# Expert weights in 2 MB transfers with runs of 4096 bytes, four slots in place of eight

## The chip, the cores and the metric

The kernel runs on one core of one Trainium2 chip, as one program. The metric is the device time of one execution in microseconds; the number compared is the median over several runs. TensorE (PE) multiplies, VectorE (DVE) and ScalarE (ACT) prepare operands, GpSimd (POOL) and SyncE (SP) mostly issue transfers. SP, ACT and POOL each have a DMA queue of their own, and all three queues are served by the same 16 DMA engines.

## The reference, cut to what matters

Two batches of 256 tokens run through two encoder layers with shared weights. The channel mixer of the second layer is a mixture of eight SwiGLU experts, of which each token uses two:

```python
def swiglu(x, w_g, w_u, w_d):
    return (jax.nn.silu(x @ w_g) * (x @ w_u)) @ w_d
...
def moe_swiglu(x, w_router, b_router, w_g, w_u, w_d):
    logits = (x @ w_router).astype(jnp.float32) + b_router.astype(jnp.float32)
    top_v, top_i = lax.top_k(logits, TOP_K)
    top_w = jax.nn.softmax(top_v, axis=-1)
    ...
    for e in range(N_EXPERTS):
        y = y + combine[..., e:e + 1] * swiglu(x, w_g[e], w_u[e], w_d[e])
    return y
```

The model width is 1024, the width of one expert 1408, everything is float32. One expert has two matrices of 1024 x 1408 (gate and up) and one of 1408 x 1024 (down), 17.3 MB together.

## The kernel before

**The work.** The first 1040 us are the two token mixers and the dense layer. Then the router picks the experts, and the tokens are sorted by expert into *items* of at most 128 rows; with these inputs there are 11 items. One loop turn handles one item and needs the whole 17.3 MB of its expert's weights.

**The order around the loop.** POOL scatters all token rows to `item_rows` in DRAM: eight indirect transfers (L1272) of 128 rows with 4096 bytes each, all of which count up the semaphore `scattered`. Item 0's own rows are gathered by PE without the scatter (`sel_mm`, L1540). In turn 0, ACT waits for `scattered` (L782) before it issues the load of item 1's rows (`load_rows`, L729), and DVE waits for it (L1119) before it starts `residual_base`, eight steps on `X` that it does in turn 0 only (L1123, L1125).

**One item on the engines.** The weights are cut into 17 *pieces* of 128 x 2048 values (`PIECES`): 0 to 10 are gate and up columns, 11 to 13 and 14 to 16 the two halves of down. 15 of them (`SPLIT`, counted by `o`) are multiplied as a high and a low part: ACT writes `ewhi` (`e_split`, L717), DVE writes `ewlo` as the difference (`e_low`, L1045), and PE does three products for each 128 rows (L1593 to L1595), 12 matmuls of 512 columns a piece. Both have three buffers (`ESPL`). Pieces 13 and 16 go to PE as they are, from `eplain` (L1601). After every second piece ACT takes a tanh of the bank (L753), DVE makes the hidden block (L1131, L1135), PE turns it (`hidden_features`, L1572), and ACT and DVE split it again (L760, L1140). Every engine has its instructions in one fixed order. So what stands behind ACT's wait for the scatter is the split of piece 6, and behind that the rest of the turn.

**The loads.** SP issues one transfer for each piece (L460). Split piece `o` goes to slot `o % 8` of a ring: six slots of 8 KB a partition in `eraw`, two in `erawx`, whose space is free only when `sel_mm` is done. A slot is free when DVE has made the low part of what it held (`e_lo`). In DRAM, a weight column block is 128 partitions of 4096 contiguous bytes (`tiles_by_column`). A piece takes half of each such row, four columns at a time, so its transfer has 512 runs of 2048 bytes; only piece 10 (two columns, whole rows) has 256 runs of 4096. SP loads item `j + 1`'s first three pieces before the turn of the loop.

Of the kernel before, what the change touches and what calls it, by code (L numbers as in the profile page):

```python
# [25 lines left out]
F32 = mybir.dt.float32  # L26
# [5 lines left out]
ACT = mybir.ActivationFunctionType  # L32
AX = mybir.AxisListType

P = 128
# [4 lines left out]
D = 1024  # L40
KD = D // P
# [9 lines left out]
FET = FE // P  # L51
# [22 lines left out]
PIECES = [("gu", b, 4 * kh, 4) for b in range(5) for kh in range(2)] + [("gu", 5, 0, 8)]  # L74
PIECES += [("dn", h, k0, kn) for h in range(2) for k0, kn in ((0, 4), (4, 4), (8, 3))]
NPC = len(PIECES)
F_SPLIT = 8
SPLIT = [p for p in range(NPC) if p not in (13, 16)]
NSP = len(SPLIT)
RAWP = [p for p in range(NPC) if p not in SPLIT]  # L80
ERING, EMAIN, ESPL = 8, 6, 3
EW = 2048
N_BLK = 6
LOADS = [len([o for o in range(NSP) if o % ERING == s]) for s in range(ERING)]

C_ID, C_BLK, C_MEAN, C_ONE, C_TRI = 0, 128, 256, 384, 512
# [52 lines left out]
def build_trunk(nc, x0, x1, dense_w, expert_gu, expert_dn, consts, slots, vecs, mix, lnrow, wr, br, xd, yd, y0, y1):  # L140
    ctx = ExitStack()
    with ctx:
# [6 lines left out]
        def at(name, shape, dt, offset=None):  # L149
            size = 4 * int(np.prod(shape[1:]))  # L150
            size = (size + 31) // 32 * 32
            if offset is None:
                offset = top[0]
                top[0] += size
            return nc.alloc_sbuf_tensor_at(name, shape, dt, offset=offset)
# [28 lines left out]
        o = o_m + 10 * 2048  # L184
# [3 lines left out]
        o = o_m + 15 * 2048  # L188
# [39 lines left out]
        assert o_m + 2 * FT * 2048 + 6144 <= o_cvh  # L228

        top[0] = o_m  # L230
        eraw = at("eraw", [P, EMAIN, EW], F32)
        ewhi = at("ewhi", [P, ESPL, EW], F32R)
        ewlo = at("ewlo", [P, ESPL, EW], F32R)
        slot_no = at("slot_no", [P, CAP], F32)
# [4 lines left out]
        o = o_m - 2 * TT * D * 4  # L239
# [1 line left out]
        xrl = at("xrl", [P, TT, D], F32R, o + TT * D * 4)  # L241
        yg = at("yg", [P, 2, TT, D], F32, o)
        eplain = at("eplain", [P, 2, EW], F32, o)
        erawx = at("erawx", [P, ERING - EMAIN, EW], F32, o + 2 * EW * 4)

        top[0] = o_xth + 2 * KD * TOK * 4
# [90 lines left out]
        in_e = [sem(f"in_e{i}") for i in range(ERING)]  # L338
        in_plain = [sem(f"in_plain{i}") for i in range(2)]
        e_hi, e_lo, e_used = sem("e_hi"), sem("e_lo"), sem("e_used")  # L340
# [18 lines left out]
        def quarters(ap):  # L359
            return ap.rearrange("p (c n) -> p c n", c=4)  # L360

        def landed(o, j):

            return j * (16 * LOADS[o % ERING]) + 16 * (o // ERING + 1)

        def raw_slot(o):

            s = o % ERING
            return eraw[:, s] if s < EMAIN else erawx[:, s - EMAIN]

        def blk(b):

            return 2 if b < 5 else 1
# [40 lines left out]
        @block.sync  # L414
        def _(sp):
            sp.dma_start(cst[:, C_ID:C_ID + P], consts[:, C_ID:C_ID + P]).then_inc(in_cst, 16)
            for b, src in ((0, x0), (1, x1)):
                sp.dma_start(X[:, 2 * b:2 * b + 2, :], src.rearrange("o (t p) d -> p (o t) d", p=P)
                             ).then_inc(in_x[b], 16)
            for g in range(RAW):  # L420
                sp.dma_start(raw[:, g, :], dense_w[g]).then_inc(in_ring[g], 16)
                if g == 0:
                    sp.dma_start(cst[:, C_BLK:], consts[:, C_BLK:]).then_inc(in_small, 16)
            sp.dma_start(vec[:, :, :], vecs).then_inc(in_small, 16)
            sp.dma_start(mixw[:, :, :, :], mix).then_inc(in_small, 16)
            sp.dma_start(wrt[:, :, :], wr.rearrange("o (k p) e -> p (o k) e", p=P)).then_inc(in_small, 16)
            sp.dma_start(brt[:, :], br.broadcast_to([P, NE])).then_inc(in_small, 16)

            def ln_rows(n):

                if n == 2:
                    sp.wait_ge(x_affine_v, TT)
                elif n == 1:
                    sp.wait_ge(x_affine, TT)
                sp.dma_start(lngb[:, :, :], lnrow[n:n + 1].broadcast_to([P, 2, D])).then_inc(in_ln, 16)

            ln_at = {LAYER_BASE[0] + 40: 0, LAYER_BASE[0] + 100: 1, LAYER_BASE[1] + 40: 2}
            for g in range(RAW, N_DENSE):
                sp.wait_ge(lo_done, g - RAW + 1)
                sp.dma_start(raw[:, g % RAW, :], dense_w[g]).then_inc(in_ring[g % RAW], 16)  # L440
                if g in ln_at:
                    ln_rows(ln_at[g])

            sp.wait_ge(mg_lo, 2 * KD)

            def expert_piece(e, p):
                what, b, k0, kn = PIECES[p]
                if what == "gu":
                    n = 2 * blk(b)
                    src = expert_gu[bass.ds(e * (2 * FET) + 4 * b, n), :, k0 * P:(k0 + kn) * P]  # L450
                else:
                    n = 4
                    src = expert_dn[bass.ds(e * KD + 4 * b, n), :, k0 * P:(k0 + kn) * P]
                if p in SPLIT:
                    o = SPLIT.index(p)
                    dst, arrived = raw_slot(o), in_e[o % ERING]
                else:
                    dst, arrived = eplain[:, RAWP.index(p)], in_plain[RAWP.index(p)]
                dst = dst[:, 0:n * kn * P].rearrange("p (c n) -> p c n", c=n)
                sp.dma_start(dst, src.rearrange("c p n -> p c n")).then_inc(arrived, 16)  # L460

            def slot_free(p, j):

                if p not in SPLIT:
                    if isinstance(j, int) and j == 0:
                        sp.wait_ge(sel_mm, 2)
                    else:
                        sp.wait_ge(e_used, (j - 1) * NPC + (p + 1))
                    return
                o = SPLIT.index(p)  # L470
                if o >= ERING:
                    sp.wait_ge(e_lo, j * NSP + (o - ERING + 1))
                elif isinstance(j, int) and j == 0:
                    if o >= EMAIN:
                        sp.wait_ge(sel_mm, 2)
                else:
                    last = max(q for q in range(NSP) if q % ERING == o)
                    sp.wait_ge(e_lo, (j - 1) * NSP + (last + 1))

            for p in range(NPC):  # L480
                slot_free(p, 0)
                expert_piece(0, p)
                if p == EMAIN - 1:
                    sp.dma_start(slot_no[:, :], slots).then_inc(in_slots, 16)
            sp.wait_ge(rt_tab, 1)
            turns = sp.value_load(tab[0:1, 16:17], min_val=NE, max_val=MAX_ITEMS)
            e = sp.value_load(tab[0:1, 1:2], min_val=0, max_val=NE - 1)
            for p in range(ESPL):
                slot_free(p, 1)
                expert_piece(e, p)  # L490
            with sp.Fori(1, turns) as j:

                e = sp.value_load(tab[0:1, bass.ds(j, 1)], min_val=0, max_val=NE - 1)
                for p in range(ESPL, NPC):
                    slot_free(p, j)
                    expert_piece(e, p)
                e = sp.value_load(tab[0:1, bass.ds(j + 1, 1)], min_val=0, max_val=NE - 1)
                for p in range(ESPL):
                    slot_free(p, j + 1)
                    expert_piece(e, p)  # L500
            for tt in range(TT):
                if tt < TT - 1:
                    sp.wait_ge(out_pool, tt + 1)
                else:
                    sp.wait_ge(y_ready, 1)
                dst = (y0, y1)[tt // 2]
                sp.dma_start(dst[0, (tt % 2) * P:(tt % 2 + 1) * P, :], X[:, tt, :]).then_inc(out_done, 16)
            sp.wait_ge(out_done, 16 * TT)
# [3 lines left out]
        def _(act):  # L512
# [195 lines left out]
            def e_split(o, j):  # L708

                p = SPLIT[o]  # L710
                act.wait_ge(in_e[o % ERING], landed(o, j))
                if o >= ESPL:
                    act.wait_ge(e_used, j * NPC + (SPLIT[o - ESPL] + 1))
                elif not isinstance(j, int):
                    act.wait_ge(e_used, (j - 1) * NPC + (SPLIT[o - ESPL] + 1))
                n = (2 * blk(PIECES[p][1]) if PIECES[p][0] == "gu" else 4) * PIECES[p][3] * P
                nc.scalar.activation(ewhi[:, o % ESPL, 0:n], raw_slot(o)[:, 0:n], ACT.Copy).then_inc(e_hi, 1)  # L717

            e_split(0, 0)
            act.wait_ge(rt_logit, 1)  # L720
# [92 lines left out]
        def _(dve):  # L813
            step = Step(dve, dve_step)
            V = nc.vector
# [170 lines left out]
            for L in range(DEPTH):  # L986
# [30 lines left out]
                for f in range(FT):  # L1017
                    lo(g0 + 2 * f + 2)
                    dve.wait_ge(ff_th, f + 1)
                    b = fb[:, f % 3, :]  # L1020
# [19 lines left out]
            def e_low(o, j):  # L1040

                p = SPLIT[o]
                n = (2 * blk(PIECES[p][1]) if PIECES[p][0] == "gu" else 4) * PIECES[p][3] * P
                dve.wait_ge(e_hi, j * NSP + (o + 1))
                V.tensor_tensor(ewlo[:, o % ESPL, 0:n], raw_slot(o)[:, 0:n], ewhi[:, o % ESPL, 0:n],  # L1045
                                ALU.subtract).then_inc(e_lo, 1)

            for tt in range(TT):
# [656 lines left out]
```

## Time and profile before

| What | Value |
|---|---|
| Median of 3 runs | 1660.32 us (1659.34 to 1661.12) |
| Profiled execution | 1659.13 us, of which 1657.3 us span from first to last instruction |
| PE busy | 1584.7 us, 96% of the span |
| DVE, ACT, POOL busy | 1155.0, 810.4, 178.0 us |
| HBM read | 300.20 MB, 196 GB/s over the span |
| SP's queue | 125440 packets, 291.32 MB |
| Mean granted TensorE clock | 0.982 of full |

The span is 1.8 us shorter than the execution's own time, and that execution is 1.2 us faster than the median. Busy time of PE is the union of its matmuls' times. "Idle before" in a row is the time for which the engine did nothing before that instruction, and the name behind the arrow is the work whose end the profile gives as the release; where that work had long ended, another wait did it, often a transfer. DMA share is the mean busy share of the 16 DMA engines, and can read a little over 1.

### The profile page before, as it was taken

What the parts mean: (1) busy time and instruction counts of PE and PEld (TensorE: products, weight loads), DVE (VectorE), ACT (ScalarE), POOL (GpSimd) and SP (SyncE); (2) the same over time, 40 slices, a digit from 0 to 9 for tenths busy, and PEclk for the clock granted to TensorE, in tenths of its full rate; (3) what the DMA queues carried; (4) which work ended last, traced back from release to release, by engine and by line L of the source; (5) the groups of instructions that cost most, each with busy time, mean ns of one, the idle gap of its engine ahead of it and who ended that gap; (6) DMA issues with size and microseconds to landing.
All of it is one profiled execution on the core that took longest, in us unless ns stands there. A gap on an engine that the chain in (4) does not pass through costs nothing.

```text
span 1657.3 us, 20014 instructions
## 1 busy us (share of the span) xinstructions
PE 1584.7 (96%) x7315; PEld 1265.9 (76%) x7315; DVE 1155.0 (70%) x1312; ACT 810.4 (49%) x1093; POOL 178.0 (11%) x115
## 2 busy tenths in 40 slices
PE   8999999999999999999999999789999999999990
PEld 7877777888888888888777788467777777777770
DVE  6888747584444423379887584698888888888886
ACT  5344442253223222163444422667777777777771
POOL 0410005151000000005000060200000000000006
PEclk9999999999999999999999999899999999999995
DMA  5232232325454232222222324399999999999964
GB/s 209 77 101 65 77 113 88 101 68 203 153 193 150 94 123 100 89 73 86 84 77 77 113 90 180 142 392 392 383 360 384 381 376 370 370 374 370 383 235 165
DMA packets 134380, 325.69 MB, mean 197 GB/s; under 512 B 7984, under 2 KB 19632, under 8 KB 133808
## 3 DMA queue, kind: packets, MB, share of 16 engines
q1 hardware_dynamic: 125440, 291.32, 49.8%
q0 software_dynamic: 5440, 20.97, 3.3%
q10 hardware_dynamic: 3440, 12.58, 1.9%
q8 instruction: 40, 0.66, 0.2%
q14 instruction: 20, 0.16, 0.0%
HBM read 300.20 MB, written 24.64 MB: 196 GB/s over the span
## 4 chain that ended last, share of the span: by engine, by line
PE 94%; DVE 3%; ACT 1%; DMA 1%; issue 1%; POOL 0%; SPq 0%; ACTq 0%; DVEq 0%
PE bank L1312 15%; PE bank L1313 15%; PE bank L1314 15%; PE bank L1593 9%; PE bank L1595 9%; PE bank L1594 9%; PE bank L1352 4%; PE bank L1351 4%; PE bank L1350 4%; PE bank L1601 3%; PE bank L1572 1%; PE bank L1424 1%; PE bank L1437 1%; DVE X L1182 1%; PE bank L1409 1%; PE bank L1305 1%
## 5 line engine op out<-in xcount | busy, mean ns | idle before, releaser
L821 DVE TENSOR_TENSOR wlo<-raw,whi 128x1024 fp32r<-128x1024 f32 x170 | 239.0, 1408 | 207.5 <-ACT whi L522 207.2
L1312 PE MATMUL bank<-xth,whi 128*128 128x512 f32 (+1 forms) x976 | 381.5, 391 | 1.8 <-DVE wlo L821 1.8
L1313 PE MATMUL bank<-xtl,whi 128*128 128x512 f32 (+1 forms) x976 | 370.8, 380 | 0.0
L1314 PE MATMUL bank<-xth,wlo 128*128 128x512 f32 (+1 forms) x976 | 370.5, 380 | 0.0
L1045 DVE TENSOR_TENSOR ewlo<-eraw,ewhi 128x2048 fp32r<-128x2048 f32 x135 | 309.0, 2290 | 66.8 <-ACT ewhi L717 66.7
L717 ACT ACTIVATE ewhi<-eraw 128x2048 fp32r<-128x2048 f32 x135 | 258.0, 1911 | 43.0 <-PE bank L1595 43.0
L522 ACT ACTIVATE whi<-raw 128x1024 fp32r<-128x1024 f32 x170 | 178.6, 1051 | 137.0 <-PE bank L1352 123.9
L1312 PEld LDWEIGHTS bank<-xth,whi 128*128 128x128 f32 x976 | 184.2, 189 | 50.7 <-issue 8.5
L1313 PEld LDWEIGHTS bank<-xtl,whi 128*128 128x128 f32 x976 | 184.2, 189 | 36.4 <-issue 3.8
L1593 PE MATMUL bank<-ewhi,xgh 128*128 128x512 f32 (+1 forms) x528 | 205.9, 390 | 6.0 <-DVE xgl L1112 4.8
L1314 PEld LDWEIGHTS bank<-xth,wlo 128*128 128x128 f32 x976 | 184.1, 189 | 35.3
L1595 PE MATMUL bank<-ewhi,xgl 128*128 128x512 f32 (+1 forms) x528 | 197.7, 374 | 0.0
L1594 PE MATMUL bank<-ewlo,xgh 128*128 128x512 f32 (+1 forms) x528 | 197.3, 374 | 0.0
L1593 PEld LDWEIGHTS bank<-ewhi,xgh 128*128 128x128 f32 x528 | 100.2, 190 | 25.0 <-issue 5.0
L1594 PEld LDWEIGHTS bank<-ewlo,xgh 128*128 128x128 f32 x528 | 100.4, 190 | 18.7 <-issue 2.4
L1595 PEld LDWEIGHTS bank<-ewhi,xgl 128*128 128x128 f32 x528 | 100.0, 189 | 18.3
L582 ACT ACTIVATE gates<-bank,hvec 128x512 f32<-128x512 f32 x48 | 33.0, 688 | 126.2 <-PE bank L1314 126.2
L909 DVE SCALAR_TENSOR_TENSOR cv<-hpad,vec,cv 128x512 f32<-128x512 f32 x120 | 89.9, 750 | 3.1
L1045 DVE TENSOR_TENSOR ewlo<-erawx,ewhi 128x2048 fp32r<-128x2048 f32 x33 | 75.6, 2292 | 7.6 <-ACT ewhi L717 6.3
L1593 PE MATMUL bank<-ewhi,hth 128*128 128x512 f32 x176 | 76.1, 432 | 0.0
L717 ACT ACTIVATE ewhi<-erawx 128x2048 fp32r<-128x2048 f32 x33 | 63.3, 1917 | 15.6 <-PE bank L1595 13.3
L1595 PE MATMUL bank<-ewhi,htl 128*128 128x512 f32 x176 | 69.3, 394 | 0.0
(235 smaller groups left out, 2230.0 us busy)
## 6 DMA issues: line engine op xcount, KB each, us to landing
eraw<-expert_gu SPq DMA_DIRECT2D x102, 1024.0 KB, 8.2
raw<-dense_w SPq DMA_DIRECT2D x170, 512.0 KB, 3.4
eraw<-expert_dn SPq DMA_DIRECT2D x33, 1024.0 KB, 8.3
erawx<-expert_gu SPq DMA_DIRECT2D x22, 1024.0 KB, 8.3
eplain<-expert_dn SPq DMA_DIRECT2D x22, 768.0 KB, 9.9
erawx<-expert_dn SPq DMA_DIRECT2D x11, 1024.0 KB, 9.3
item_rows<-zero POOLq DMA_DIRECT2D x8, 1024.0 KB, 4.8
rows<-item_rows ACTq DMA_DIRECT2D x11, 512.0 KB, 7.2
```

Source lines behind the costliest of these rows:

```text
L522: nc.scalar.activation(whi[:, g % SPL, :], raw[:, g % RAW, :], ACT.Copy).then_inc(hi_done, 1)
L717: nc.scalar.activation(ewhi[:, o % ESPL, 0:n], raw_slot(o)[:, 0:n], ACT.Copy).then_inc(e_hi, 1)
L821: V.tensor_tensor(wlo[:, g % SPL, :], raw[:, g % RAW, :], whi[:, g % SPL, :], ALU.subtract).then_inc(lo_done, 1)
L909: ins = V.scalar_tensor_tensor(acc, src, w, acc, ALU.mult, ALU.add)
L1045: V.tensor_tensor(ewlo[:, o % ESPL, 0:n], raw_slot(o)[:, 0:n], ewhi[:, o % ESPL, 0:n], ALU.subtract).then_inc(e_lo, 1)
L1312: mm(out, wh, xh, start=first, stop=False)
L1313: mm(out, wh, xl, start=False, stop=False)
L1314: return mm(out, wl, xh, start=False, stop=last)
L1350: mm(out, ah[:, k, t], wh, start=(k == 0), stop=False)
L1593: mm(out, ah[:, k, :], wh, start=(k == 0), stop=False)
L1594: mm(out, ah[:, k, :], wl, start=False, stop=False)
L1595: ins = mm(out, al[:, k, :], wh, start=False, stop=(k == last - 1))
```

## The change

The ring now has four slots of 16 KB a partition, three in `eraw` and one in `erawx`, on the same addresses as before. One transfer fills a slot with a *slab*: both halves of four columns (pieces 2i and 2i+1), 512 runs of 4096 bytes, 2 MB. Slab 5 is piece 10 alone, 1 MB. Slabs 6 and 7 are the first eight rows of tiles of the two down halves, pieces 11, 12 and 14, 15. The two plain pieces ("a" and "b") stay as they are, and are loaded behind slabs 6 and 7. A slot is free when the low part of the slab's last piece is made (`SLAB_END`). Two slabs of the next item are loaded before the turn, in place of three pieces. ACT and DVE read a piece out of its slab as four runs of 512 values; what they write and what PE reads is laid out as before.

```diff
-ERING, EMAIN, ESPL = 8, 6, 3
+ERING, EMAIN, ESPL = 4, 3, 3
...
+SLABS = [("gu", b, 4 if b < 5 else 2) for b in range(6)] + [("dn", h, 4) for h in range(2)]
+NSL = len(SLABS)
+LOAD = [0, 1, 2, 3, 4, 5, 6, "a", 7, "b"]
+AHEAD = 2
...
+SLAB_END = [max(o for o, p in enumerate(SPLIT) if slab_of(p) == i) for i in range(NSL)]
...
-        eraw = at("eraw", [P, EMAIN, EW], F32)
+        eraw = at("eraw", [P, EMAIN, 2 * EW], F32)
...
+                    what, b, n = SLABS[i]
+                    k0, kn, dst, arrived = 0, KD, slab(i), in_e[i % ERING]
                 if what == "gu":
-                    n = 2 * blk(b)
                     src = expert_gu[bass.ds(e * (2 * FET) + 4 * b, n), :, k0 * P:(k0 + kn) * P]
...
-                if o >= ERING:
-                    sp.wait_ge(e_lo, j * NSP + (o - ERING + 1))
...
+                elif i >= ERING:
+                    sp.wait_ge(e_lo, j * NSP + (SLAB_END[i - ERING] + 1))
                 elif isinstance(j, int) and j == 0:
-                    if o >= EMAIN:
+                    if i >= EMAIN:
                         sp.wait_ge(sel_mm, 2)
...
-                act.wait_ge(in_e[o % ERING], landed(o, j))
+                act.wait_ge(in_e[slab_of(p) % ERING], landed(slab_of(p), j))
...
-                nc.scalar.activation(ewhi[:, o % ESPL, 0:n], raw_slot(o)[:, 0:n], ACT.Copy).then_inc(e_hi, 1)
+                nc.scalar.activation(by_column(ewhi[:, o % ESPL], p), piece_of_slab(p), ACT.Copy).then_inc(e_hi, 1)
...
-                V.tensor_tensor(ewlo[:, o % ESPL, 0:n], raw_slot(o)[:, 0:n], ewhi[:, o % ESPL, 0:n],
+                V.tensor_tensor(by_column(ewlo[:, o % ESPL], p), piece_of_slab(p), by_column(ewhi[:, o % ESPL], p),
```

On SP, the loads for item 0 stood like this; `sel_mm` is the gather of item 0's rows, `e_lo` a low part that is done, and a shape is partitions x columns x values:

```order
L460 DMA eraw<-expert_gu 128x4x512 [waits mg_lo]
L460 DMA eraw<-expert_gu 128x4x512 x5
L484 DMA slot_no<-slots 128x128
L460 DMA erawx<-expert_gu 128x4x512 [waits sel_mm] x2
L460 DMA eraw<-expert_gu 128x4x512 [waits e_lo] x2
L460 DMA eraw<-expert_gu 128x2x1024 [waits e_lo]
L460 DMA eraw<-expert_dn 128x4x512 [waits e_lo] x2
L460 DMA eplain<-expert_dn 128x4x384 [waits sel_mm]
```

Now the same place holds:

```order
L483 DMA eraw<-expert_gu 128x4x1024 [waits mg_lo]
L483 DMA eraw<-expert_gu 128x4x1024 x2
L504 DMA slot_no<-slots 128x128
L483 DMA erawx<-expert_gu 128x4x1024 [waits sel_mm]
L483 DMA eraw<-expert_gu 128x4x1024 [waits e_lo]
L483 DMA eraw<-expert_gu 128x2x1024 [waits e_lo]
L483 DMA eraw<-expert_dn 128x4x1024 [waits e_lo]
L483 DMA eplain<-expert_dn 128x4x384 [waits sel_mm]
```

Behind the wait for `sel_mm` stand one transfer of 2 MB and one of 2 MB that waits for the low part of piece 1, where two transfers of 1 MB and one more that waits for piece 0 stood.

On ACT, in the loop turn, the wait for the scatter stood between the second tanh and the split of piece 6:

```order
L717 ACTIVATE ewhi<-eraw 128x2048 [waits e_used]
L750 REGISTER_ALU
L753 ACTIVATE eb<-bank 128x256 [waits e_used]
L729 ISA [waits scattered]
L729 DMA rows<-item_rows 128x1024
L717 ACTIVATE ewhi<-erawx 128x2048 [waits e_used,in_e6]
```

After the change this is:

```order
L736 ACTIVATE ewhi<-eraw 128x2048 [waits e_used]
L769 REGISTER_ALU
L772 ACTIVATE eb<-bank 128x256 [waits e_used]
L748 ISA [waits scattered]
L748 DMA rows<-item_rows 128x1024
L736 ACTIVATE ewhi<-erawx 128x2048 [waits e_used,in_e3]
```

Nothing moved here but the slot that the split waits for: piece 6 is in slot 3, with piece 7 beside it.

## Rows read from the trace of the kernel before

**Rows 1.** Chain that ended last, in order of time: start us, us, what.

```profile
1068.26 0.43 PE bank L1593
...
1083.32 1.91 ACT ewhi L717
...
1106.08 0.59 PE bank L1572 x2
...
1110.17 0.23 PE bank L1593
...
1113.74 0.87 PE bank L1547 x8
...
1162.85 0.87 PE bank L1547 x8
```

**Rows 2.** Stretches: length, then PE, PEld, DVE, ACT, POOL busy; PEclk, DMA share, GB/s.

```profile
1062.00:1064.00 2.00, 0.00 (x0) 0.00 (x0) 0.38 (x1) 1.97 (x6) 1.39 (x3) 1.00 0.92 303
...
1065.30:1068.60 3.30, 1.99 (x5) 1.61 (x6) 2.92 (x3) 0.35 (x1) 2.85 (x2) 0.50 1.01 393
...
1066.00:1080.00 14.00, 13.39 (x49) 10.81 (x50) 10.44 (x8) 6.24 (x5) 5.94 (x4) 0.78 1.03 414
...
1105.00:1119.00 14.00, 12.92 (x50) 9.65 (x51) 13.83 (x14) 8.99 (x14) 0.00 (x0) 0.88 1.05 387
...
1213.00:1262.00 49.00, 49.00 (x224) 38.30 (x223) 40.71 (x34) 36.86 (x40) 0.00 (x0) 1.00 1.01 364
1229.00:1231.00 2.00, 2.00 (x11) 1.65 (x10) 1.97 (x3) 2.00 (x2) 0.00 (x0) 1.00 1.00 412
1231.00:1237.00 6.00, 6.00 (x29) 4.86 (x27) 5.65 (x6) 4.47 (x5) 0.00 (x0) 1.00 0.79 233
```

**Rows 3.** ACT in order of time, item 0, around the wait for the scatter.

```profile
1080.62 0.39 ACT L753 ACTIVATE eb<-bank 128x256 f32<-128x256 f32 x1 [0.56 <-PE bank L1595]
1082.82 0.38 ACTq L729 DMA_DIRECT2D rows<-item_rows  x1
1083.30 1.92 ACT L717 ACTIVATE ewhi<-erawx 128x2048 fp32r<-128x2048 f32 x1 [2.29 <-PE bank L1595]
```

**Rows 4.** DVE in order of time, item 0.

```profile
1066.29 4.49 DVE L1045 TENSOR_TENSOR ewlo<-eraw,ewhi 128x2048 fp32r<-128x2048 f32 x2
...
1085.25 2.29 DVE L1045 TENSOR_TENSOR ewlo<-erawx,ewhi 128x2048 fp32r<-128x2048 f32 x1 [2.08 <-ACT ewhi L717]
...
1093.69 2.29 DVE L1045 TENSOR_TENSOR ewlo<-eraw,ewhi 128x2048 fp32r<-128x2048 f32 x1 [0.29 <-ACT ewhi L717]
```

**Rows 5.** PE in order of time: first matmul of item 0, first of its piece 6.

```profile
1066.61 0.79 PE L1593 MATMUL bank<-ewhi,xgh 128*128 128x512 f32 x1 [4.79 <-DVE xgl L1112]
...
1087.60 0.50 PE L1593 MATMUL bank<-ewhi,xgh 128*128 128x512 f32 x1 [1.18 <-DVE ewlo L1045]
```

**Rows 6.** SP in order of time: first loads behind the wait for `sel_mm`.

```profile
1060.07 0.92 SPq L460 DMA_DIRECT2D erawx<-expert_gu  x2
```

**Rows 7.** DMA queues, 1066 to 1080 us: packets, MB, share of 16 engines (q0 POOL, q1 SP).

```profile
q0 software_dynamic: 1024, 3.74, 65.4%
q1 hardware_dynamic: 1020, 2.04, 37.7%
```

**Rows 8.** DMA queues, 1124 to 1126 us (q0 loads `lngb`, rows of 8192 bytes).

```profile
q0 software_dynamic: 83, 0.68, 81.9%
q1 hardware_dynamic: 79, 0.15, 19.7%
```

**Rows 9.** DVE and ACT in order of time, item 3: low part 9, then item 4's first split.

```profile
1245.83 2.29 DVE L1045 TENSOR_TENSOR ewlo<-eraw,ewhi 128x2048 fp32r<-128x2048 f32 x1 [0.29 <-ACT ewhi L717]
...
1261.08 1.92 ACT L717 ACTIVATE ewhi<-eraw 128x2048 fp32r<-128x2048 f32 x1 [0.77 <-PE bank L1595]
```

**Rows 10.** Groups by line, ACT, one item: count, busy us, mean ns, idle before.

```profile
L753 ACT ACTIVATE eb<-bank 128x256 f32<-128x256 f32 x5 | 1.9, 384 | 3.0 <-PE bank L1595 3.0
L760 ACT ACTIVATE hth<-bank 128x256 fp32r<-128x256 f32 x4 | 1.5, 385 | 3.2 <-PE bank L1572 3.2
```

More of the change, by code:

```diff
@@ L80, with slab_of @@
 RAWP = [p for p in range(NPC) if p not in SPLIT]
-ERING, EMAIN, ESPL = 8, 6, 3
+ERING, EMAIN, ESPL = 4, 3, 3
 EW = 2048
 N_BLK = 6
-LOADS = [len([o for o in range(NSP) if o % ERING == s]) for s in range(ERING)]
+SLABS = [("gu", b, 4 if b < 5 else 2) for b in range(6)] + [("dn", h, 4) for h in range(2)]
+NSL = len(SLABS)
+LOAD = [0, 1, 2, 3, 4, 5, 6, "a", 7, "b"]
+AHEAD = 2
+def slab_of(p):
+    what, b, k0, kn = PIECES[p]
+    return b if what == "gu" else 6 + b
+SLAB_END = [max(o for o, p in enumerate(SPLIT) if slab_of(p) == i) for i in range(NSL)]
 C_ID, C_BLK, C_MEAN, C_ONE, C_TRI = 0, 128, 256, 384, 512
@@ L243, in build_trunk @@
         eplain = at("eplain", [P, 2, EW], F32, o)
-        erawx = at("erawx", [P, ERING - EMAIN, EW], F32, o + 2 * EW * 4)
+        erawx = at("erawx", [P, ERING - EMAIN, 2 * EW], F32, o + 2 * EW * 4)
         top[0] = o_xth + 2 * KD * TOK * 4
@@ L360, in quarters, with landed, slab, piece_of_slab @@
             return ap.rearrange("p (c n) -> p c n", c=4)
[L362 to L369, printed above, removed]
+        def landed(i, j):
+            return j * (16 * NSL // ERING) + 16 * (i // ERING + 1)
+        def slab(i):
+            s, n = i % ERING, SLABS[i][2]
+            t = eraw[:, s] if s < EMAIN else erawx[:, s - EMAIN]
+            return t[:, 0:n * D].rearrange("p (c n) -> p c n", c=n)
+        def piece_of_slab(p):
+            k0, kn = PIECES[p][2:]
+            return slab(slab_of(p))[:, :, k0 * P:(k0 + kn) * P]
+        def by_column(t, p):
+            n, kn = SLABS[slab_of(p)][2], PIECES[p][3]
+            return t[:, 0:n * kn * P].rearrange("p (c n) -> p c n", c=n)
         def blk(b):
@@ L444, in _, with expert_load, slot_free @@
             sp.wait_ge(mg_lo, 2 * KD)
-            def expert_piece(e, p):
-                what, b, k0, kn = PIECES[p]
+            def expert_load(e, i):
+                if i in ("a", "b"):
+                    h = "ab".index(i)
+                    what, b, n, k0, kn = "dn", h, 4, F_SPLIT, FET - F_SPLIT
+                    dst = eplain[:, h, 0:n * kn * P].rearrange("p (c n) -> p c n", c=n)
+                    arrived = in_plain[h]
+                else:
+                    what, b, n = SLABS[i]
+                    k0, kn, dst, arrived = 0, KD, slab(i), in_e[i % ERING]
                 if what == "gu":
-                    n = 2 * blk(b)
                     src = expert_gu[bass.ds(e * (2 * FET) + 4 * b, n), :, k0 * P:(k0 + kn) * P]
                 else:
-                    n = 4
                     src = expert_dn[bass.ds(e * KD + 4 * b, n), :, k0 * P:(k0 + kn) * P]
[L454 to L459, printed above, removed]
                 sp.dma_start(dst, src.rearrange("c p n -> p c n")).then_inc(arrived, 16)
-            def slot_free(p, j):
-                if p not in SPLIT:
+            def slot_free(i, j):
+                if i in ("a", "b"):
                     if isinstance(j, int) and j == 0:
@@ L467, in slot_free @@
                     else:
-                        sp.wait_ge(e_used, (j - 1) * NPC + (p + 1))
-                    return
-                o = SPLIT.index(p)
-                if o >= ERING:
-                    sp.wait_ge(e_lo, j * NSP + (o - ERING + 1))
+                        sp.wait_ge(e_used, (j - 1) * NPC + (RAWP["ab".index(i)] + 1))
+                elif i >= ERING:
+                    sp.wait_ge(e_lo, j * NSP + (SLAB_END[i - ERING] + 1))
                 elif isinstance(j, int) and j == 0:
-                    if o >= EMAIN:
+                    if i >= EMAIN:
                         sp.wait_ge(sel_mm, 2)
                 else:
[L477 to L483, printed above, removed]
+                    sp.wait_ge(e_lo, (j - 1) * NSP + (SLAB_END[i - ERING] + 1))
+            for i in LOAD:
+                slot_free(i, 0)
+                expert_load(0, i)
+                if i == EMAIN - 1:
                     sp.dma_start(slot_no[:, :], slots).then_inc(in_slots, 16)
@@ L487, in _ @@
             e = sp.value_load(tab[0:1, 1:2], min_val=0, max_val=NE - 1)
-            for p in range(ESPL):
-                slot_free(p, 1)
-                expert_piece(e, p)
+            for i in LOAD[:AHEAD]:
+                slot_free(i, 1)
+                expert_load(e, i)
             with sp.Fori(1, turns) as j:
                 e = sp.value_load(tab[0:1, bass.ds(j, 1)], min_val=0, max_val=NE - 1)
-                for p in range(ESPL, NPC):
-                    slot_free(p, j)
-                    expert_piece(e, p)
+                for i in LOAD[AHEAD:]:
+                    slot_free(i, j)
+                    expert_load(e, i)
                 e = sp.value_load(tab[0:1, bass.ds(j + 1, 1)], min_val=0, max_val=NE - 1)
-                for p in range(ESPL):
-                    slot_free(p, j + 1)
-                    expert_piece(e, p)
+                for i in LOAD[:AHEAD]:
+                    slot_free(i, j + 1)
+                    expert_load(e, i)
             for tt in range(TT):
@@ L715, in e_split @@
                     act.wait_ge(e_used, (j - 1) * NPC + (SPLIT[o - ESPL] + 1))
-                n = (2 * blk(PIECES[p][1]) if PIECES[p][0] == "gu" else 4) * PIECES[p][3] * P
-                nc.scalar.activation(ewhi[:, o % ESPL, 0:n], raw_slot(o)[:, 0:n], ACT.Copy).then_inc(e_hi, 1)
+                nc.scalar.activation(by_column(ewhi[:, o % ESPL], p), piece_of_slab(p), ACT.Copy).then_inc(e_hi, 1)
             e_split(0, 0)
@@ L1042, in e_low @@
                 p = SPLIT[o]
-                n = (2 * blk(PIECES[p][1]) if PIECES[p][0] == "gu" else 4) * PIECES[p][3] * P
                 dve.wait_ge(e_hi, j * NSP + (o + 1))
-                V.tensor_tensor(ewlo[:, o % ESPL, 0:n], raw_slot(o)[:, 0:n], ewhi[:, o % ESPL, 0:n],
+                V.tensor_tensor(by_column(ewlo[:, o % ESPL], p), piece_of_slab(p), by_column(ewhi[:, o % ESPL], p),
                                 ALU.subtract).then_inc(e_lo, 1)
```

## The prediction

> **What bounds the kernel now.** I read the chain that ended last first, then stretches of the loop, then ACT, DVE and PE around each wait that the chain shows, and last the DMA queues there.
>
> In the chain, the block of eight PE transposes for the next item's rows comes at 1113.74 and again at 1162.85 us [rows 1]: an item takes 49.1 us, and between the two the chain is PE's. In the stretch of one item PE is busy for 49.00 of 49.00 us, while DVE has 40.71 and ACT 36.86 [rows 2]. So from item 1 on PE is the bound, although the DMA engines read as full too (share 1.01). That share is not a bound: in the same item the engines fall to a share of 0.79 and 233 GB/s for 6 us [rows 2], because SP has nothing that it may load. One item moves 17.30 MB of weights and 0.52 MB each of rows in and out, 18.35 MB; at the 387 GB/s that loads of 2048-byte runs reach when they alone flow [rows 2], that is 47.4 us, less than 49.1.
>
> Item 0 is another matter. There the chain leaves PE at 1083.32 us for an ACT split, goes on over DVE, and is back on PE for good at 1106.08 [rows 1]. The split is that of piece 6. The row puts its 2.29 us of idle time down to PE, but PE's result was there: the tanh that ran at 1080.62 needs the same one. Between the two, ACT issued the load of item 1's rows at 1082.82 [rows 3], and in the code a wait for `scattered` stands directly ahead of that issue. So ACT stood for about 1.8 us (1081.0 to 1082.8) until the last of the eight scatter transfers had landed. DVE then waited 2.08 us for this split, and after it had but one gap, of 0.29 us [rows 4], up to the hidden block that PE takes at 1106.08. PE waited 1.18 us for the low part [rows 5]. In item 0, then, **each microsecond by which the scatter ends later is a microsecond of the whole time**: ACT, DVE and PE have no slack left behind it.
>
> **The change part by part.**
>
> *Fewer transfers, longer runs.* SP issues 10 loads an item in place of 17. Nothing waits for SP's issue time, so that is worth nothing. Longer runs are faster: loads of 2048-byte runs flow at 387 GB/s, and 412 was reached where 4096-byte runs flowed, piece 10's and those of the row transfers [rows 2]. That makes 44.5 us an item in place of 47.4, both below PE's 49.1: no gain from item 1 on.
>
> *The read of a slab in four runs of 512.* ACT's tanh, which reads its bank in runs of 128 with gaps, takes 384 ns for 256 values; the split of the hidden block reads 256 values without gaps in 385 ns [rows 10]. I cost it at nothing. If it cost something, PE covers it from item 1 on, where ACT and DVE have 8 us and more of 49 idle; in item 0 DVE has no cover for six low parts, and 1% of 2.29 us each would be 0.14 us.
>
> *Fewer, larger slots.* A slab waits for the low part of a second piece, and lands as a whole. The tightest case that I find is slab 0 of the next item. It is released by low part 9, at 1245.83 + 2.29 = 1248.12 us, and wanted by ACT at 1261.08 [rows 9], 13.0 us later. Ahead of it in the queue are slab 7, released by low part 7 some 6 us earlier, and the plain piece of 0.79 MB. At 412 GB/s slab 7 and the plain piece take 7.0 us and slab 0 takes 5.1. Counting 1.9 us from issue to first data (below), slab 7's data starts some 4 us before slab 0 is released, if nothing else is queued; then slab 0's data ends 8 us after its release. With another piece and a row transfer in the way (0.79 + 0.52 MB, 3.2 us) that is 11.3 us, and the margin is 1.7 us. ACT does the split 6 us or more ahead of PE's need, so a miss of a few us isn't seen by PE. No cost, with a thin margin.
>
> *The scatter in item 0.* This is the term that counts. The scatter runs on POOL's queue beside SP's loads. From 1066 to 1080 us POOL's queue moved 3.74 MB in 1024 packets and SP's 2.04 MB in 1020 [rows 7], 414 GB/s together [rows 2]. The queues take turns by packet, one for one, and a packet is one run: POOL's are 4096 bytes and SP's 2048. It is so elsewhere too: when POOL loads `lngb` in rows of 8192 bytes, 83 of its packets pass beside 79 of SP's, with 0.68 MB against 0.15 [rows 8]. So a queue's share goes with the length of its runs. With 4096-byte runs on both sides the scatter gets half: 414 / 2 = 207 GB/s in place of 3.74 MB / 14 us = 267. Its 8 x 128 x 4096 bytes = 4.19 MB then take 20.3 us in place of 15.7: **4.6 us later**, if SP's queue never runs dry.
>
> It may run dry for a moment. Before, 3 MB were released at 1060.07 [rows 6] and soon after; now it is slab 3 alone, 2 MB. Its data flows from about 1062, 1.9 us after the issue, at 303 GB/s and rising [rows 2]. The scatter begins near 1065: 0.45 of its 4.19 MB lie outside the 14 us of [rows 7], 1.7 us at its rate, at both ends. By then some 1.1 MB of slab 3 have passed (3 us at 303 to 412 GB/s), and the other 1.0 MB last until 1069.8 at 207 GB/s. Slab 4 is released by low part 1 at about 1066.29 + 2.28 = 1068.6 [rows 4], and its data flows at 1070.5. In the gap of 0.7 us the scatter has all engines and wins back as much; if slab 3 flows at 412 GB/s at once, the gap is 1.4 us. Slab 4 lasts 10 us at that share, and slab 5, released two pieces later (2.7 to 5.1 us each), follows without a gap. Bounds 3.2 and 4.6 us; I take **3.8 us**. The scatter's end moves from 1082.8 to about 1086.6, and with it ACT's issue, the split of piece 6 (to 1087.1) and all of DVE's and PE's work behind it.
>
> The Trainium skill speaks against this step: in "DMA: Bandwidth & Descriptors", section "SWDGE vs HWDGE vs iDMA", a packet is the point at which a DMA engine switches queues, and holds up to 64 descriptors and preferably 4096 bytes. By that, two runs of 2048 would already pass as one packet, the shares would be equal now, and the sum would be zero. The counts in [rows 7] contradict it, so I go by the rows.
>
 The 12 matmuls of a piece then take 5.1 us in place of 2.7. If piece 6 runs so in full, it loses 2.4 us, and the chain passes through it to DVE's low part 9, which has 0.29 us to spare; if the clock has recovered, or DVE is later anyway, it loses nothing. Bounds 0 and 2.4; I take 1.0, nearer to zero, since part of the slow time falls into the wait itself and another slow stretch later in item 0 can go away.
>
> **Sum.** 3.8 + 1.0 = 4.8 us on the profiled execution's 1659.1, that is 1663.9. The median of the runs is 1.2 us above that execution, so I predict **1665.1 us**, +0.29%.
>
> **The rivals.**
>
> *No effect on the scatter.* The engines share by bytes (as by the skill's rule above), or a limit outside them keeps the scatter at 267 GB/s. Against it stand two pairs of queues with equal counts and unequal bytes. Then every term is zero: 1660.3 us.
>
> *The effect is smaller than the bound of measurement.* SP's queue runs dry for longer, say 2 us, and the clock costs nothing: +2.5 us, 1662.8. For it: slab 4 hangs on a single release. Against it: that release is timed by DVE, ahead of anything that the change moves, and slab 3 covers the time to it but for 0.7 to 1.4 us.
>
> *The loads are the bound (the other side).* If the full DMA share is what holds PE in the loop, 412 in place of 387 GB/s gives 2.9 us an item, 32 us over 11 items: 1628 us. It decides only where PE waits for a split that waits for a load. Against it are PE's 49.00 of 49.00 us and the 6 us at 233 GB/s.
>
> *Slabs land too late.* If a slab's queue is 4 us longer than I count, PE waits in each item; 2 us in ten items make 20 us, 1685. For it is the margin of 1.7 us. Against it is PE's distance behind the split.
>
> **How the numbers follow.** The forecast has 0.55; no effect 0.15; the small effect 0.14; loads as the bound 0.06; late slabs 0.08; 0.02 is left for others. A measurement of this kernel tells about 0.2% (3.3 us) from no change. Slower is the forecast and the late slabs, without a little of the forecast's lower end: 0.62. No change is the second and third case and that end: 0.30. Faster is 0.08. The range reaches down to no effect with the runs' own spread, 1659.0, and up to both upper bounds (4.6 + 2.4 us) with the same spread, 1668.5. What it leaves out is the two far cases and the tails.
>
> **What would show it.** From 1066 to 1080 us, the two queues should have about equal packets and equal megabytes, near 2.9 each. ACT's issue of the row load should come at about 1086.6, DVE's idle time ahead of the first low part from `erawx` should be near 6 us in place of 2.08, and PE's ahead of piece 6 near 5. The transposes should come at about 1118.5 in place of 1113.74, and then every 49.1 us as before. I am wrong if the issue of the row load stays at 1082.8, if an item takes other than 49.1 us, or if ACT's wait ahead of a split of a first half-slab is for a transfer.

## The result, and the profile after

The changed kernel takes 1664.77 us (median of 13 runs, 1662.66 to 1668.14) against 1660.29 us for the kernel before in the same rounds; the ratio is 1.0028 with a 95% interval of 1.0020 to 1.0037. It is slower, by 4.5 us. Predicted were 1665.1 us and a range of 1659.0 to 1668.5. The profiled execution took 1664.77 us, with a span of 1662.9 us.

The chain of the changed kernel, in order of time, now holds the scatter itself, in the columns of [rows 1]:

```profile
1070.51 16.45 DMA item_rows<-X,ridx
1087.14 0.38 ACTq L748
1087.62 1.92 ACT ewhi L736
1089.57 2.30 DVE ewlo L1063
1091.91 0.80 PE bank L1611
1092.71 0.42 PE bank L1612
...
1119.14 0.87 PE bank L1565 x8
...
1168.25 0.87 PE bank L1565 x8
```

The last scatter transfer is issued at 1070.51 us and lands 16.45 us later. Only then does ACT issue the load of item 1's rows, and split piece 6. Before, the chain put that split down to PE [rows 1, 3]. The transposes that end turn 0 come at 1119.14 in place of 1113.74, and the next ones 49.1 us later, as before: turn 0 has grown, the items behind it have not.

ACT, DVE and PE of the changed kernel, in order of time, with the idle time ahead of each row and its release in brackets (the three rows are from three answers, in this order):

```profile
1087.62 1.91 ACT L736 ACTIVATE ewhi<-erawx 128x2048 fp32r<-128x2048 f32 x1 [5.69 <-PE bank L1613]
```

```profile
1089.57 2.29 DVE L1063 TENSOR_TENSOR ewlo<-erawx,ewhi 128x2048 fp32r<-128x2048 f32 x1 [5.46 <-ACT ewhi L736]
...
1099.75 2.29 DVE L1063 TENSOR_TENSOR ewlo<-eraw,ewhi 128x2048 fp32r<-128x2048 f32 x1 [1.38 <-ACT ewhi L736]
```

```profile
1067.42 0.79 PE L1611 MATMUL bank<-ewhi,xgh 128*128 128x512 f32 x1 [4.79 <-DVE xgl L1130]
1091.91 0.80 PE L1611 MATMUL bank<-ewhi,xgh 128*128 128x512 f32 x1 [4.57 <-DVE ewlo L1063]
1104.22 0.43 PE L1590 MATMUL bank<-cst,eh 128*128 128x128 f32 x2 [1.25 <-DVE eh L1153]
1112.14 0.43 PE L1590 MATMUL bank<-cst,eh 128*128 128x128 f32 x2 [1.86 <-DVE eh L1153]
```

The waits of ACT, DVE and PE ahead of piece 6 were 2.29, 2.08 and 1.18 us in the kernel before [rows 3 to 5]; now they are 5.69, 5.46 and 4.57. DVE's low part 9 waits 1.38 us, where it had 0.29. By the order of the work this is the slow clock behind PE's wait, passed on: PE turns a hidden block behind piece 6, ACT splits that block, and only then makes the split that low part 9 waits for.

The two DMA queues in the changed kernel, from 1066 to 1080 us, which is the stretch that the prediction named, then from 1070 to 1074 and from 1074 to 1082 (packets, MB, share; q0 is POOL's, q1 is SP's):

```profile
q0 software_dynamic: 856, 3.13, 54.9%
q1 hardware_dynamic: 651, 2.60, 46.5%
```

```profile
q0 software_dynamic: 331, 1.22, 75.4%
q1 hardware_dynamic: 122, 0.43, 26.6%
```

```profile
q1 hardware_dynamic: 435, 1.78, 54.1%
q0 software_dynamic: 432, 1.57, 48.1%
```

The prediction had about 2.9 MB for each queue from 1066 to 1080 us. The two are not equal there, because this stretch holds a gap. From 1070 to 1074 SP's queue was short of work, and the scatter moved 1.22 MB in 4 us, 305 GB/s: this is the gap between slab 3 and slab 4. Read in steps of half a microsecond, SP's queue moved next to nothing from 1071.2 to 1073.0 us. From 1074 on the packets are one for one again, as in [rows 7], but now the bytes are nearly so too: 1.57 MB in 8 us is 196 GB/s for the scatter, where it had 267. It is not quite half because 48 of its 432 packets there hold only 4 bytes; those count as packets too, while all 435 of SP's hold 4096.

Stretches of the changed kernel, with the columns of [rows 2]: behind PE's wait, and one item.

```profile
1090.30:1096.90 6.60, 4.99 (x12) 3.97 (x13) 6.57 (x6) 3.38 (x3) 0.00 (x0) 0.50 0.89 304
...
1218.60:1267.60 49.00, 49.00 (x224) 38.25 (x223) 40.71 (x34) 35.89 (x40) 0.00 (x0) 1.00 0.99 374
```

All 12 matmuls of piece 6 started at 0.50 of the clock. In the item PE is busy for 49.00 of 49.00 us, as before.

### The profile page after: what moved, and what is told of

The parts are those of the page before. It is cut to its first block, busy times and chain, and to the rows that moved or that the text cites. A ratio compares the mean times of both kernels' runs of the same rounds, so it can differ in the third digit from the quotient of the medians.

```text
span 1662.9 us, 19713 instructions
## 1 busy us (share of the span) xinstructions
PE 1586.7 (95%) x7315; PEld 1267.8 (76%) x7315; DVE 1155.2 (69%) x1312; ACT 810.0 (49%) x1093; POOL 177.0 (11%) x115
## 4 chain that ended last, share of the span: by engine, by line
PE 92%; DVE 4%; DMA 2%; ACT 1%; issue 1%; POOL 1%; ACTq 0%; SPq 0%; DVEq 0%
PE bank L1330 15%; PE bank L1331 14%; PE bank L1332 14%; PE bank L1611 9%; PE bank L1613 9%; PE bank L1612 9%; PE bank L1370 4%; PE bank L1368 4%; PE bank L1369 4%; PE bank L1619 3%; PE bank L1590 1%; PE bank L1442 1%; DMA item_rows<-X,ridx 1%; PE bank L1455 1%; DVE X L1200 1%; PE bank L1427 1%
## 5 line engine op out<-in xcount | busy, mean ns | idle before, releaser
L1063 DVE TENSOR_TENSOR ewlo<-eraw,ewhi 128x2048 fp32r<-128x2048 f32 x124 | 283.6, 2290 | 67.8 <-ACT ewhi L736 67.6
L736 ACT ACTIVATE ewhi<-eraw 128x2048 fp32r<-128x2048 f32 x124 | 236.8, 1911 | 44.5 <-PE bank L1613 41.6
L1063 DVE TENSOR_TENSOR ewlo<-erawx,ewhi 128x2048 fp32r<-128x2048 f32 x44 | 100.8, 2290 | 11.0 <-ACT ewhi L736 9.7
L736 ACT ACTIVATE ewhi<-erawx 128x2048 fp32r<-128x2048 f32 x44 | 84.3, 1915 | 17.6 <-PE bank L1613 15.3
```

Source lines behind the costliest of these rows:

```text
L736: nc.scalar.activation(by_column(ewhi[:, o % ESPL], p), piece_of_slab(p), ACT.Copy).then_inc(e_hi, 1)
L1063: V.tensor_tensor(by_column(ewlo[:, o % ESPL], p), piece_of_slab(p), by_column(ewhi[:, o % ESPL], p), ALU.subtract).then_inc(e_lo, 1)
```

## The experiments

The theory: queues that share the DMA engines take turns run by run; longer runs on SP's queue take share from the scatter; the scatter ends later, and ACT's wait for it puts that on the path. The main rival: the larger slots, released and landed as a whole, cost the time. "Turn 0" below is the time from the start of PE's first matmul of item 0 to the start of the transposes that end the turn, in PE's timeline of each profiled execution; "row load" is ACT's issue of item 1's rows, from the same zero. Both come from one profile of each kernel. In all nine, item 0's first matmuls run at a granted clock of 0.50, for 2.9 us (e3, e6) up to 6.2 us (e2). So where ACT doesn't wait for the scatter, two values of turn 0 can differ by over 1 us from this alone.

| Kernel | Median, us | Ratio to before (95%) | Row load, us | Turn 0, us | Later items, us |
|---|---|---|---|---|---|
| before | 1660.29 | | 16.20 | 46.96 | 49.1 |
| changed | 1664.77 | 1.0028 (1.0020 to 1.0037) | 19.72 | 51.56 | 49.1 |
| e1 short runs beside the scatter | 1659.32 | 1.0000 (0.9991 to 1.0009) | 16.57 | 46.72 | 49.1 |
| e2 changed, wait 3 splits later | 1661.84 | 1.0014 (1.0005 to 1.0023) | 23.80 | 45.48 | 49.55 |
| e3 before, scatter started later | 1665.60 | 1.0033 (1.0021 to 1.0046) | 21.72 | 53.69 | 49.1 |
| e4 before, wait 3 splits later | 1662.29 | 1.0017 (1.0008 to 1.0026) | 23.47 | 45.83 | 49.55 |
| e5 changed, wait 2 splits later | 1657.61 | 0.9988 (0.9979 to 0.9997) | 21.19 | 46.12 | 49.1 |
| e6 before, wait 2 splits later | 1657.12 | 0.9988 (0.9979 to 0.9997) | 18.81 | 43.90 | 49.1 |
| e7 quarter runs beside the scatter | 1657.93 | 0.9990 (0.9981 to 0.9999) | 14.14 | 44.41 | 49.1 |

The kernel before ran beside each set: 1659.92 us for e1 to e4, 1659.64 for e5 to e7.

**e1: short runs beside the scatter alone.** The slots of the changed kernel, with two of its transfers halved (the counts that ACT waits for grow to match):

```diff
+                if isinstance(e, int) and i in (3, 4):
+                    for h in range(2):
+                        sp.dma_start(dst[:, :, 512 * h:512 * h + 512], src[:, :, 512 * h:512 * h + 512]).then_inc(arrived, 16)
```

> The changed kernel, but slabs 3 and 4 of item 0 (the two that load beside the scatter) go out as two transfers each with runs of 2048 bytes; slots, releases and all later items stay as changed. If the length of the runs beside the scatter is the cause, POOL's queue gets about 267 GB/s again, the scatter ends about 3.5 us earlier than in the changed kernel (ACT's issue of the row load about 16.2 us after item 0's first matmul, not 19.7), and the time goes back to the kernel before, 1660.3 us within 1. If the larger slots and their later releases are the cause, it stays at 1664.8.

The DMA queues of this run from 1066 to 1080 us:

```profile
q0 software_dynamic: 1042, 3.81, 66.6%
q1 hardware_dynamic: 1001, 1.98, 36.5%
```

The scatter has 3.81 MB / 14 us = 272 GB/s again, the row load comes at 16.57 us, and the time is that of the kernel before, within the 0.09% of its interval. So the long runs of two slabs, of eight in each of 11 items, make the whole loss; the others cost nothing that shows, nor do the larger slots and the reads in four runs. ACT still waits until the whole of such a slab has landed, so an earlier landing of its first half isn't what helped. But the transfers are smaller here too, and this run can't tell that from the shorter runs; the next one can.

**e3: the scatter late, no load changed.** The kernel before, with one wait:

```diff
             pool.wait_ge(rt_row, 1)
+            pool.wait_ge(xg_hi, 1)
```

> The kernel before, with one wait more on POOL: the scatter starts when ACT has made the first half of item 0's high parts, 3.7 us later. No load is changed. If the end of the scatter alone sets the loss, a scatter that ends 2.5 to 3.7 us later costs as much here as in the changed kernel: PE's wait ahead of piece 6 grows from 1.18 to 4 or 5 us, 1663.5 to 1665 us. If the slabs themselves are the cause, it stays at 1660.3.

ACT and PE of this run, in order of time:

```profile
1088.67 1.91 ACT L717 ACTIVATE ewhi<-erawx 128x2048 fp32r<-128x2048 f32 x1 [8.99 <-DMA item_rows<-X,ridx]
```

```profile
1092.96 0.79 PE L1594 MATMUL bank<-ewhi,xgh 128*128 128x512 f32 x1 [7.86 <-DVE ewlo L1045]
```

The dose was larger than expected: the row load comes 5.5 us later than in the kernel before, and PE waits 7.86 us. Turn 0 grows by 6.7 us and the median by 5.7. So the end of the scatter alone, with pieces of 1 MB, makes a loss like that of the changed kernel. There 3.5 us of delay make 4.6 of turn 0, here 5.5 make 6.7: about one for one, and 1.1 to 1.2 us on top. Why the dose was larger stands in the DMA queues. POOL issued the scatter 4.4 us later (1064.30 against 1059.86), so that it was still running when piece 10 passed it, the one piece of this kernel with runs of 4096 bytes. From 1070 to 1079 us the scatter moved 2.43 MB, 270 GB/s; from 1079 to 1082, beside piece 10, 0.59 MB, 197 GB/s. Piece 10 is a transfer of 1 MB, so it is the length of the runs that slows the scatter, and not the size of the transfer.

**e2 and e4: the wait out of the way.** In both kernels the wait and the row load go behind the split of the third hidden block:

```diff
-                    if p == 3:
-                        act.wait_ge(scattered, 16 * 2 * TT)
-                        load_rows(j + 1)
                     if p % 2 == 0 and p >= 2:
                         if p < 10:
                             hidden_high(p // 2 - 1, j)
+                    if p == 6:
+                        act.wait_ge(scattered, 16 * 2 * TT)
+                        load_rows(j + 1)
```

> The changed kernel, with ACT's wait for the scatter and the load of the next item's rows moved behind the split of the third hidden block (three splits later in the turn). The scatter is as slow as in the changed kernel, but nobody should wait for it. If the wait on ACT is the way by which the scatter costs time, PE's wait ahead of piece 6 (4.57 us) is gone or under 0.5 us and with it the slow clock behind it: 1658.5 to 1659.5 us, 1 to 2 below the kernel before. If slabs cost time in another way, it stays above 1660.3.

> The kernel before, with ACT's wait for the scatter and the load of the next item's rows three splits later, as in the second run of this set. By the theory the wait of 1.18 us on PE goes: 1658.5 to 1659.5 us, and no difference to the changed kernel with the same move beyond 0.5 us. If the slabs have a cost or a gain of their own, the two differ by more.

Turn 0 did as expected: 45.48 and 45.83 us, and PE has no wait ahead of piece 6. The time did not, since each later item grew by 0.45 us. PE's row with idle time from item 1 of e4:

```profile
1149.57 0.43 PE L1572 MATMUL bank<-cst,eh 128*128 128x128 f32 x2 [0.45 <-DVE eh L1135]
```

ACT in the same run, around the new place in item 2, and DVE there:

```profile
1193.20 0.39 ACT L760 ACTIVATE hth<-bank 128x256 fp32r<-128x256 f32 x1 [0.96 <-PE bank L1572]
1193.44 0.36 ACTq L729 DMA_DIRECT2D rows<-item_rows  x1
1193.92 1.92 ACT L717 ACTIVATE ewhi<-eraw 128x2048 fp32r<-128x2048 f32 x1 [0.33 <-issue]
1195.96 0.38 ACT L753 ACTIVATE eb<-bank 128x256 f32<-128x256 f32 x1
```

```profile
1195.87 2.29 DVE L1045 TENSOR_TENSOR ewlo<-eraw,ewhi 128x2048 fp32r<-128x2048 f32 x1 [0.73 <-ACT ewhi L717]
1198.08 0.42 DVE L1131 SCALAR_TENSOR_TENSOR eb<-eb,bank 128x256 f32<-128x256 f32 x1
```

The issue takes 0.36 us of ACT and leaves a gap ahead of the split, which starts 0.72 us after the split of the hidden block, where 0.28 us lie between the same two in the kernel before (1194.51 and 1194.79). This place has no room for the 0.44 us: DVE's low part waits for the split, DVE's hidden block stands behind that low part, and PE waits for the hidden block once an item. Ten items take 4.5 us, most of the 6.1 that turn 0 gave back in e2 against the changed kernel, and more than the 1.1 that it gave back in e4 against the kernel before. My expectations had costed the issue at nothing, and so both times are 2 us and more above them. What these two show of the change itself is that the kernels with and without slabs are 0.45 us apart, in intervals that lie on each other.

**e5 and e6: the same move to a place with room.** Only the place differs, behind the third tanh:

```diff
-                    if p == 3:
+                    if p == 5:
                         act.wait_ge(scattered, 16 * 2 * TT)
```

> The changed kernel, with ACT's wait for the scatter and the row load behind the third tanh of the turn in place of the second (two splits later, one split earlier than in the runs that moved it three). The scatter's end at about 19.5 us after item 0's first matmul is then just behind ACT, which comes there at about 20.3. If the 0.45 us by which every later item grew in those runs comes from the place of the issue, behind the split hidden block, and not from the move as such, items take 49.1 us again, turn 0 stays near 45.5 us, and the time is 1658 to 1659.5 us, 5 to 6 below the changed kernel. If a later row load costs each item in any place, items stay at 49.5 us and the time at 1661.8.

> The kernel before, with the same move to the third tanh. By the theory turn 0 is near 45.8 us in place of 47.0 and items stay at 49.1: 1658.5 to 1659.5 us, the same as the changed kernel with this move within 0.5 us, since slabs have no cost or gain of their own. If slabs cost time outside item 0, this one is faster than that one.

Items are at 49.1 us again, and both kernels are at 0.9988 of the time before, 1657.61 and 1657.12 us. ACT and PE of e5:

```profile
1087.98 0.38 ACTq L748 DMA_DIRECT2D rows<-item_rows  x1
1088.53 1.92 ACT L736 ACTIVATE ewhi<-eraw 128x2048 fp32r<-128x2048 f32 x1 [1.46 <-DMA item_rows<-X,ridx]
```

```profile
1092.82 0.50 PE L1611 MATMUL bank<-ewhi,xgh 128*128 128x512 f32 x1 [0.28 <-DVE ewlo L1063]
```

The scatter ended later here than in the changed kernel (the row load comes at 21.19 us, where 19.5 were expected for the scatter's end), and ACT still waits for it a little, but PE loses 0.28 us where it lost 4.57. With the wait moved, the medians with and without slabs are 0.5 us apart, in the same interval: slabs cost nothing that this measurement can tell, and gain nothing. Both kernels came out a little faster than the expectations. Turn 0 of the two profiles differs by more, 46.12 against 43.90 us. Most of this is not the slabs: the slow clock at the start of item 0 lasts 5.5 us in e5 and 2.9 in e6, which is worth half the difference, 1.3 us (an estimate). PE's 0.28 us and a wait for a hidden block that is 0.4 us longer in e5 make most of the rest.

**e7: quarter runs.** As e1, with four transfers of 1024-byte runs for each of the two slabs:

```diff
...
+                    for h in range(4):
+                        sp.dma_start(dst[:, :, 256 * h:256 * h + 256], src[:, :, 256 * h:256 * h + 256]).then_inc(arrived, 16)
```

> The changed kernel, but slabs 3 and 4 of item 0 go out as four transfers each with runs of 1024 bytes. If queues take turns run by run, POOL's queue gets about four fifths (some 330 GB/s), the scatter ends 2 to 3 us earlier than in the kernel before (about 13 to 14 us after item 0's first matmul), ACT does not wait for it, and turn 0 takes 45.5 to 46.5 us: 1658.5 to 1660 us, unless slab 3 itself then lands after ACT wants piece 6. If the share goes by bytes and only the larger slab matters, the scatter ends at 19.5 us and the time stays at 1664.8.

The DMA queues of this run from 1068 to 1076 us, and ACT:

```profile
q0 software_dynamic: 680, 2.49, 76.2%
q1 hardware_dynamic: 776, 0.77, 27.3%
```

```profile
1079.66 0.38 ACTq L754 DMA_DIRECT2D rows<-item_rows  x1
1080.21 1.92 ACT L742 ACTIVATE ewhi<-erawx 128x2048 fp32r<-128x2048 f32 x1 [0.33 <-issue]
```

The scatter gets 311 GB/s and 76% of the bytes, near the four fifths that a turn by runs gives, and its packets stand at 680 to SP's 776. The row load comes at 14.14 us, ACT doesn't wait at all, and the kernel is 1.7 us faster than the one before; the interval leaves 0.2 to 3.2 us. Turn 0 and the time came out lower than expected, at 44.41 and 1657.93 us. The same slabs, in shorter runs while the scatter runs, cure what the longer runs cost.

## Why the prediction was right, point by point

*PE is the bound from item 1 on, longer runs gain nothing there.* Right: items take 49.1 us in all kernels whose row load stands where ACT has room, with 2048-byte and with 4096-byte runs.

*The scatter ends later because shares go with run lengths.* Right in cause and nearly in size. e1, e3 and e7 move its end by the runs beside it or by its start alone. The row load came 3.5 us later, counted from item 0's first matmul (19.72 against 16.20), where 3.8 was predicted. That the size came so close is in part luck, since two errors nearly cancel. SP's queue was dry not for 0.7 us but for about 1.8, more than the 1.4 of the prediction's bound: slab 4 was issued at 1069.40, and its data flowed from about 1073, some 3.5 us later and not 1.9. That takes about 1.1 us off the term. Against it, the scatter moved 196 GB/s beside SP's loads, where 207 were forecast; the prediction took every packet of the scatter for a run of 4096 bytes, but in [rows 7] 111 of the 1024 hold 4 bytes. For some 3.5 MB this adds about 0.9 us (both are estimates).

*Every microsecond of it is a microsecond of the whole.* Right: 3.5 of the 4.6 us by which turn 0 grew. From the row load to PE's first matmul of piece 6 it is 4.8 us in the kernel before, in the changed one and in e3.

*The clock behind the wait.* The remaining 1.1 us, predicted as 1.0 between 0 and 2.4. Piece 6 ran wholly at 0.50 of the clock, which by itself is the upper bound; but the kernel before had a slow stretch about 1106 us, behind its wait of 1.86 us for a hidden block. Its stretches, with the columns of [rows 2], the first two behind the wait of 1.18 us ahead of piece 6:

```profile
1085.80:1089.00 3.20, 2.02 (x9) 1.37 (x8) 3.20 (x3) 3.20 (x3) 0.00 (x0) 1.00 1.03 398
1089.20:1092.50 3.30, 2.92 (x15) 2.13 (x14) 3.27 (x4) 1.20 (x3) 0.00 (x0) 1.00 1.05 385
...
1106.30:1109.60 3.30, 3.30 (x10) 2.62 (x9) 3.27 (x4) 0.42 (x2) 0.00 (x0) 0.50 1.05 387
```

The changed kernel has the same wait of 1.86 us, ahead of 1112.14, and the clock is at 1.00 behind it. e1 shows how the parts add up, since there the clock is at 1.00 from before the row load to the end of the turn: from PE's first matmul of piece 6 to the transposes it takes 25.3 us, the kernel before 26.0, the changed kernel 27.1. By these single profiles the slow piece 6 cost about 1.8 us, and the slow stretch that went away gave back about 0.7. That it went away can't be put down to the change: the wait ahead of it doesn't decide it, since e4, e5 and e6 have such a stretch behind that wait and e1, e2 and e7 have none. What does decide it stays open, so that the term came out near 1.0 is in part luck. In e3 the balance of 1.2 us has other parts, 3.7 us of piece 6 and a later stretch of some 3 us.

*Read in four runs, fewer transfers, larger slots: nothing.* Right in time (e1, and e5 beside e6); a low part takes 2.29 us and a split 1.91 to 1.92 us with the four runs and without. The margin of slab 0, worked out as 1.7 us, was thinner than that: in two items ACT did wait for it, for 1.12 us and as here:

```profile
1267.47 1.91 ACT L736 ACTIVATE ewhi<-eraw 128x2048 fp32r<-128x2048 f32 x1 [1.75 <-DMA eraw<-expert_gu]
```

That is the sign that I had named for being wrong. It was not one, since the split is far enough ahead of PE's need: PE is busy for 49.00 of 49.00 us from 1262 to 1311, and again from 1507 to 1556, behind the other wait (1512.38). The sign should have been PE's wait, not ACT's.

Of the sum's 4.8 us, 4.6 are found in turn 0 of the two profiles and 4.5 in the medians. The two profiled executions are 5.6 us apart, because the changed one also came to item 0's first matmul 0.8 us later. Over the nine profiles that moment lies between 1065.5 and 1068.9 us, kernels with and without slabs mixed.

## What to carry to other kernels

Here two queues on the same DMA engines took turns about one run for one run, so that their shares went with the length of their runs: before lengthening the runs of a bulk load, look at what else is in flight beside it, and who waits for that. A wait in an engine's fixed order that is for something which only a later item needs belongs behind the work of this item, but at a place where the engine has room for the issue itself: 0.36 us in the wrong place cost 0.45 us in each of ten items. A DMA share near 1 (0.99 to 1.01 in an item here) with a PE that never waits is no reason to speed up the loads.

## What the runs showed of the hardware

With 1024-byte runs SP's queue moved 776 packets beside 680 of 4096 bytes, with 2048-byte runs 1001 beside 1042, with 4096-byte runs 435 beside 432: a turn is about one run in all three. It is least exact with the shortest runs: in e7 it was 532 to 519 from 1068 to 1074 us, but 462 to 327 from 1074 to 1078, and the reason stays open. Packets of 4 bytes take a turn as well: 48 of the 432 are of this kind. Shorter runs on a bulk load can make a kernel faster: in e7 by 1.7 us. Slab 4's data flowed about 3.5 us after its issue, beside the scatter, in the changed kernel, in e2 and in e5. PE's clock was at 0.50 for 6.6 us around the end of a 4.57 us wait in the changed kernel, and it stayed at 1.00 behind the wait of 1.18 us in the kernel before.
